# Output projection and MLP gate/up on the fp32 weights as they land, in column tiles, with sixteen ring slots

### What is the reference?

```python
y = jnp.concatenate([from_heads(a), mlstm_output(hm, o, g_hn)], axis=-1) @ w_out      # 2048 x 2048
x = layer_norm(ALPHA * x + mod[..., 2, :] * y, ln1_g, ln1_b)
h = modulate(x, mod, 3)
gu = h @ w_up                                            # 2048 x 11264
gate = dwconv_centred(gu[..., :D_FF], conv_w, conv_b)    # needs one neighbour token on each side
f = (jax.nn.silu(gate) * gu[..., D_FF:]) @ w_down        # 5632 x 2048
x = layer_norm(ALPHA * x + mod[..., 5, :] * f, ln2_g, ln2_b)
```

### Which lines change?

The rounding and the remainder of stream units are gone. Output, gate and up units are multiplied in fp32 as they land. The 64 own tokens are a stationary of 64 columns, with two column blocks of the unit (or, in the MLP, two contraction blocks) going to the two halves of the output partitions; the first 32 rows, which hold the two halo tokens, are a second, 32-column product for output and gate, four blocks of the unit going to the four quarters of the partitions. The pieces are folded together later by small matmuls with `fold` and with `V_FOLD4`. The freed room makes 16 ring slots from the start, in plain rotation, and several first fills are issued at other points. The residual join works on 128 rows; `turn_gate` has eight matmuls for four; the second affine of the layer norm moves from GpSimd to VectorE.

```diff
-SLOTS = [4, 12, 20, 152, 124, 140, 92, 84, 164, 36]
-HI = 3
-NSLOT = len(SLOTS) - 1
-JOIN = KT + NSLOT
+SLOTS = [4, 12, 20, 152, 116.75, 132.75, 140.75, 160, 168, 28, 84, 92, 100, 108, 44, 124.75]
+NSLOT = len(SLOTS)
+SLOT_OF = [n % NSLOT for n in range(NW)]
-STREAM_BESIDE = [6, 8, 10]
+STREAM_BESIDE = {9: 3, 10: 5, 11: 7}
+HALO = 32
...
             def fetch_stream(n):
-                if SLOT_BEFORE[n] is not None:
-                    sp.wait_ge(unit_done, SLOT_BEFORE[n] + 1)
-                elif n == JOIN:
-                    sp.wait_ge(lvar_ready, 1)
+                if n >= NSLOT:
+                    sp.wait_ge(unit_done, n - NSLOT + 1)
                 elif n == 3:
                     sp.wait_ge(dve_ada_done, IN_STREAM * KT)
                 elif n == 4:
-                    sp.wait_ge(q_done, 1)
-                    sp.wait_ge(k_done, 1)
-                elif n == 7:
-                    sp.wait_ge(y_done, 2)
-                elif n == 8:
-                    sp.wait_ge(w_turned, ML_HEADS)
-                elif n > 4:
-                    sp.wait_ge(s_done, ML_HEADS)
+                    sp.wait_ge(ctx_done, 2 * KVK)
+                elif n in (5, 6):
+                    sp.wait_ge(q_done, n - 2)
+                    sp.wait_ge(k_done, n - 2)
+                elif n in (7, 8):
+                    sp.wait_ge(w_turned, ML_HEADS)
+                elif n == 9:
+                    sp.wait_ge(dve_ada_done, ADA_PARTS * KT)
+                    sp.wait_ge(row_sent, 48)
+                elif n in (10, 11):
+                    sp.wait_ge(y_done, 2)
+                elif n in (12, 13, 14):
+                    sp.wait_ge(g_done, KT)
+                elif n == 15:
+                    sp.wait_ge(v_done, 1)
...
             fetch_wv(1)
+            for n in range(5, 9):
+                fetch_stream(n)
             for k in range(2, KT):
...
-            def s_hi_part(n):
-                act.wait_ge(ring_in[SLOT_OF[n]], 16 * SLOT_FILL[n])
-                if n >= HI:
-                    act.wait_ge(unit_done, n - HI + 1)
-                for cols in pieces(n):
-                    nc.scalar.activation(s_hi[:, n % HI, cols], ring[SLOT_OF[n]][:, cols], ACT.Copy).then_inc(s_hi_ready, 1)
...
-            def s_lo_part(n):
-                for c, cols in enumerate(pieces(n)):
-                    dve.wait_ge(s_hi_ready, piece_count(n) + 1 + c)
-                    nc.vector.tensor_tensor(ring_lo[SLOT_OF[n]][:, cols], ring[SLOT_OF[n]][:, cols],
-                                            s_hi[:, n % HI, cols].bitcast(F32), ALU.subtract).then_inc(s_lo_ready, 1)
...
+            def halo_part(bank, stationary, w, first, last):
+                for q in range(4):
+                    mm = nc.tensor.matmul(ps[q * HALO:(q + 1) * HALO, bank, :], stationary(q), w[:, q * 512:(q + 1) * 512],
+                                          start=first, stop=last)
+                return mm
...
             def out_unit(n):
-                if n % 4 == 0:
-                    pe.wait_ge(y_lo_ready, n // 4 + 1)
-                hi = s_hi[:, n % HI]
-                row_unit(n, [(y_hi[:, n, :], hi), (y_lo[:, n, :], hi), (y_hi[:, n, :], ring_lo[SLOT_OF[n]])], n == 0, n == KT - 1)
+                ring_wait(n)
+                w, first, last = ring[SLOT_OF[n]], n == 0, n == KT - 1
+                mm = halo_part(2, lambda q: y[:, n, 0:HALO], w, first, last)
...
+                for c in range(2):
+                    for r in range(2):
+                        cols = slice((2 * r + c) * 512, (2 * r + c + 1) * 512)
+                        mm = nc.tensor.matmul(ps[r * OWN:(r + 1) * OWN, c, :], y[:, n, NT - OWN:], w[:, cols], start=first,
+                                              stop=last)
...
             def mlp_unit(n):
                 j, s = divmod(n - GATE0, 8)
-                pe.wait_ge(s_lo_ready, piece_count(n + 1))
...
-                    if s < 4:
-                        mm = passes(ps[:, j % 2, :], n, cols, [(x_st[:, k, 0:NT], s_hi[:, n % HI]), (x_lo[:, k, :], s_hi[:, n % HI]),
-                                                               (x_st[:, k, 0:NT], ring_lo[SLOT_OF[n]])], k == 0, k == KT - 1)
-                    else:
-                        mm = passes(ps[:, 2 + j % 2, :], n, cols, [(x_st[:, k, 2:], s_hi[:, n % HI]), (x_st[:, k, 2:NT], ring_lo[SLOT_OF[n]])],
-                                    k == 0, k == KT - 1)
+                ring_wait(n)
+                w, first, last, k = ring[SLOT_OF[n]], s % 4 == 0, s % 4 == 3, 4 * (s % 4)
+                bank = j % 2 + 2 * (s // 4)
+                for e in range(4):
+                    r = e % 2
+                    mm = nc.tensor.matmul(ps[r * OWN:(r + 1) * OWN, bank, :], x1[:, k + e, NT - OWN:],
+                                          w[:, e * 512:(e + 1) * 512], start=first and e < 2, stop=last and e >= 2)
+                if s < 4:
...
+                    mm = halo_part(4 + j % 2, lambda q: x1[:, k + q, 0:HALO], w, first, last)
                 mm.then_inc(unit_done, 1)
```

More of the change, by code:

```diff
@@ L186 @@
 NW = len(STREAM)
-SLOTS = [4, 12, 20, 152, 124, 140, 92, 84, 164, 36]
-HI = 3
-NSLOT = len(SLOTS) - 1
-JOIN = KT + NSLOT
[L193 to L204, removed]
+SLOTS = [4, 12, 20, 152, 116.75, 132.75, 140.75, 160, 168, 28, 84, 92, 100, 108, 44, 124.75]
+NSLOT = len(SLOTS)
+SLOT_OF = [n % NSLOT for n in range(NW)]
+SLOT_FILL = [n // NSLOT + 1 for n in range(NW)]
 GATE0 = KT
@@ L244 @@
     "w_uv": [P, KVK, HEADS * VD], "w_m": [P, 2, ML_HEADS, 2, P], "w_v": [KT, P, ML_INNER],
-    "stream": [NW, P, D], "ln": [4, D], "fold": [P, NT + OWN],
+    "stream": [NW, P, D], "ln": [4, D], "fold": [P, NT + OWN + NT],
     "x_own": [NT, D], "xT_own": [P, KT, NT], "rot_own": [ROPE, 2, NT], "own": [P, LB, NT], "mask": [D_LO, 2, TOK],
-    "valid": [NT, NP], "order": [NT, NT],
+    "valid": [NT, NP],
 }
@@ L360, in build_program @@
     ring = [at(f"ring{i}", [P, D], kb) for i, kb in enumerate(SLOTS)]
-    ring_lo = [at(f"ring_lo{i}", [P, D], kb, F32R) for i, kb in enumerate(SLOTS)]
-    s_hi = at("s_hi", [P, HI, D], 100, F32R)
-    shift_r = at("shift_r", [NT, D], 28)
     res = at("res", [NT, D], 36)
[L365 to L373, removed]
+    nrm = at("nrm", [NT, D], 36)
+    gate1 = at("gate1", [P, D // 2], 52)
+    gate1h = at("gate1h", [P, 512], 203)
+    x1m = at("x1m", [NT, D], 58)
+    scale2 = at("scale2", [NT, D], 66)
+    shift2 = at("shift2", [NT, D], 74)
+    gain_r = at("gain_r", [NT, D], 66)
+    shift_r = at("shift_r", [NT, D], 74)
+    x1 = at("x1", [P, KT, NT], 198.8125)
+    fold = at("fold_s", [P, NT + OWN + NT], 176)
     valid = at("valid_s", [NT, NP], 179)
-    order = at("order_s", [NT, NT], 177.25)
     lstat = at("lstat", [NT, 4, 6], 177.75)
@@ L380, in build_program @@
     h_all = at("h_all", [P, FC, OWN], 52)
[L381 to L389, removed]
+    gsb = at("gsb", [P, 512], 185)
+    hsb = at("hsb", [P, 512], 187)
+    usb = at("usb", [P, 512], 189)
+    conv = at("conv", [P, 4, OWN], 63)
+    conv_b = at("conv_b", [P, 4, OWN], 64)
+    conv_c = at("conv_c", [P, 4, OWN], 65)
+    act_out = at("act_out", [P, 4, OWN], 82.25)
+    gT = at("gT", [P, 4 * NT], 191)
+    upT = at("upT", [P, 4, OWN], 192.0625)
+    gate2 = at("gate2", [P, D // 2], 203)
+    down_sb = at("down_sb", [P, D // 2], 185)
     ps = stack.enter_context(nc.psum_tensor("ps", [P, 8, 512], F32))
@@ L395, in build_program @@
     const_in, small_in = sem("const_in"), sem("small_in")
-    ada_in = [sem(f"ada_in{s}") for s in range(4)]
+    ada_in = [sem(f"ada_ring_in{s}") for s in range(4)]
     ada_used, rows_kept, mod_turned, mod_ready = sem("ada_used"), sem("rows_kept"), sem("mod_turned"), sem("mod_ready")
@@ L604, in _ @@
                 fetch_wv(k)
-                if k in STREAM_BESIDE:
-                    fetch_stream(5 + STREAM_BESIDE.index(k))
-            for n in range(5 + len(STREAM_BESIDE), NSLOT):
+                for n in STREAM_BESIDE:
+                    if STREAM_BESIDE[n] == k:
+                        fetch_stream(n)
+            sp.wait_ge(g_done, KT)
+            sp.dma_start(res[:], io["x_own"]).then_inc(res_in, 16)
+            for n in (12, 13, 14):
                 fetch_stream(n)
-            sp.wait_ge(g_done, KT)
-            sp.dma_start(res[:], io["x_own"]).then_inc(rows_in, 16)
-            sp.wait_ge(v_done, 1)
+            for dst, name in [(fold, "fold"), (valid, "valid"), (spread, "spread")]:
+                sp.dma_start(dst[:], io[name]).then_inc(fold_in, 16)
+            fetch_stream(15)
             sp.wait_ge(row_sent, 48)
-            for dst, m in [(gate1, 0), (shift2, 1), (scale2, 2)]:
+            sp.wait_ge(halo_zeroed, 1)
+            for r in range(2):
+                src = mod_d[0, 2 * r:2 * r + 2].rearrange("a m -> (a m)")
+                sp.dma_start(gate1[r * OWN:(r + 1) * OWN, :], src.partition_broadcast(OWN)).then_inc(rows_in, 16)
+            for c in range(4):
```

(146 more changed lines are left out.)

169 lines of the change are left out of this document (66 added, 103 removed).

### What does the profiler show before the change?

The page is one execution under the profiler, slowest core; times in us unless marked ns, Lnnn a source line. Parts: engine busy times, 40 slices in busy tenths (PEclk is TensorE's granted clock), DMA queues, the critical chain, the costliest instruction groups (busy, mean ns, idle before and its releaser), DMA issues.

```text
span 1066.1 us, 12375 instructions; the slowest of 8 cores (1054.3 to 1066.1 us)
## 1 busy us (share of the span) xinstructions
PE 891.8 (84%) x4184; PEld 553.9 (52%) x4184; DVE 605.0 (57%) x603; ACT 376.3 (35%) x403; POOL 207.3 (19%) x213
## 2 busy tenths in 40 slices
PE   3498899689999795898998897999798999777665
PEld 0255566456667772375786554655455565422211
DVE  0233247967667583768655857777978887400003
ACT  0223134222221222224322653777477777300000
POOL 0000001111212120121000000245854444510000
PEclk9698899788898897889999886899999999899998
DMA  8999969988999899774386986999899999999993
GB/s 272 334 335 344 332 216 291 281 271 267 328 314 336 305 326 331 229 273 159 119 297 227 292 315 181 341 341 347 311 337 327 329 339 340 345 338 339 344 341 130
DMA packets 60369, 315.10 MB, mean 296 GB/s; under 512 B 7296, under 2 KB 8040, under 8 KB 35972
## 3 DMA queue, kind: packets, MB, share of 16 engines
q1 hardware_dynamic: 41876, 247.20, 69.1%
q0 software_dynamic: 18432, 67.12, 19.2%
HBM read 313.67 MB, written 0.57 MB: 295 GB/s over the span
## 4 chain that ended last, share of the span: by engine, by line
PE 45%; DMA 29%; DVE 12%; issue 6%; ACT 5%; POOL 2%; DVEq 0%; SPq 0%; POOLq 0%; ACTq 0%
PE ps L1920 16%; DMA ring<-stream 12%; DMA wada<-ada 8%; DMA raw<-z_w 5%; DVE ring_lo L1392 5%; PE ps L1541 3%; PE ps L1576 3%; PE ps L1594 3%; PE ps L1550 2%; ACT s_hi L954 2%; PE ps L1904 2%; DVE dve_acc L1151 2%; PE ps L1539 2%; DMA late_w<-ada 2%; PE ps L1575 2%
## 5 line engine op out<-in xcount | busy, mean ns | idle before, releaser
L1392 DVE TENSOR_TENSOR ring_lo<-ring,s_hi 128x2048 fp32r<-128x2048 f32 (+1 forms) x107 | 250.8, 2368 | 62.8 <-ACT s_hi L954 62.6
L954 ACT ACTIVATE s_hi<-ring 128x2048 fp32r<-128x2048 f32 (+1 forms) x107 | 197.8, 1862 | 77.9 <-PE ps L1920 64.1
L1920 PE MATMUL ps<-s_hi,x_st 128*128 128x512 f32 (+1 forms) x352 | 146.4, 422 | 26.9 <-DVE ring_lo L1392 26.9
L1920 PE MATMUL ps<-ring_lo,x_st 128*64 128x512 f32 (+1 forms) x352 | 142.0, 414 | 0.0
L1151 DVE SCALAR_TENSOR_TENSOR dve_acc<-dve_w,cT_s,dve_acc 128x1024 f32<-128x1024 f32 x90 | 115.4, 1282 | 24.2 <-DMA dve_w<-ada 18.5
L653 POOL DMA_DIRECT2D dve_w<-ada x96 | 51.1, 533 | 340.7 <-DVE dve_acc L1151 177.9
L2024 PE MATMUL ps<-ring,h_all 128*64 128x512 f32 x352 | 83.2, 600 | 32.3 <-DMA ring<-stream 31.2
L1057 DVE TENSOR_TENSOR w_lo<-raw,w_hi 128x1024 fp32r<-128x1024 f32 x22 | 26.9, 1223 | 144.1 <-ACT w_hi L736 144.1
L1920 PEld LDWEIGHTS ps<-s_hi,x_st 128*128 128x128 f32 (+1 forms) x352 | 61.5, 175 | 73.7 <-issue 44.4
L671 POOL TENSOR_TENSOR conv<-gT,vecs 128x256 f32<-128x256 f32 x11 | 24.2, 2199 | 291.0 <-ACT gT L1001 291.0
L736 ACT ACTIVATE w_hi<-raw 128x1024 fp32r<-128x1024 f32 x22 | 23.3, 1059 | 162.3 <-DMA raw<-z_w 162.3
(11 more groups left out here) (279 smaller groups left out, 1568.6 us busy)
## 6 DMA issues: line engine op xcount, KB each, us to landing
ring<-stream SPq DMA_DIRECT2D x148, 1024.0 KB, 18.0
dve_w<-ada POOLq DMA_DIRECT2D x96, 512.0 KB, 7.6
wada<-ada SPq DMA_DIRECT2D x32, 1024.0 KB, 16.2
raw<-z_w SPq DMA_DIRECT2D x54, 512.0 KB, 8.7
late_w<-ada POOLq DMA_DIRECT2D x32, 512.0 KB, 5.6
wv<-w_v SPq DMA_DIRECT2D x16, 512.0 KB, 5.0
xT_s<-xT SPq DMA_DIRECT2D x4, 1536.0 KB, 18.6
xnat_s<-xnat SPq DMA_DIRECT2D x16, 384.0 KB, 7.8
```

Of the source, the lines that this page charges most:

```text
L954: nc.scalar.activation(s_hi[:, n % HI, cols], ring[SLOT_OF[n]][:, cols], ACT.Copy).then_inc(s_hi_ready, 1)
L1392: nc.vector.tensor_tensor(ring_lo[SLOT_OF[n]][:, cols], ring[SLOT_OF[n]][:, cols], s_hi[:, n % HI, cols].bitcast(F32), ALU.subtract).then_ ...
L1920: mm = nc.tensor.matmul(dst[0:rows, :], lhs, w[:, cols], start=first and p == 0, stop=last and p == len(stationary) - 1)
```

### How long did it take before?

| what | value |
|---|---|
| time, median of 3 runs | 1069.75 us (1068.03 to 1072.51) |
| profiled execution: span of the slowest core | 1066.1 us (cores 1054.3 to 1066.1) |
| TensorE busy | 891.8 us, 84% |
| VectorE, ScalarE, GpSimd busy | 605.0, 376.3, 207.3 us |
| stream remainders on VectorE (L1392) | 250.8 us |
| stream roundings on ScalarE (L954) | 197.8 us |
| three-pass stream matmuls (L1920) | 146.4 + 142.0 + 71.5 us |
| HBM read | 313.67 MB, 295 GB/s over the span |
| stream units | 148 of 1 MB, 18.0 us from issue to landing |

### What happened to the run time?

Change in run time: -1.7%.

The changed kernel took 1052.53 us (median of 4 runs, 1051.88 to 1054.68), the kernel before 1070.76 us (4 runs). The ratio is 0.9828 with an interval of 0.9805 to 0.9851: 18.2 us, or 1.7%, faster. The prediction was 1047 us, with 1032 to 1063 us as its range. Times and ratios leave out executions in which the cores of one die ran at a lower granted clock and took over 1% longer, and each ratio is to runs of the kernel before made beside it.

What follows compares the result with a forecast made beforehand. The prediction took the weight stream to bound the kernel from the MLP on. Seven and a half more units landed, at 3.07 us each, would save 23 us: 1069.75 - 23 = 1047 us, range 1032 to 1063 us.

Steps and rivals of the forecast that it cites:

- The stream bounds the kernel from the MLP on: From the MLP on, the DMA engines are full at 341 GB/s, 3.07 us for a unit of 1.05 MB.
- The rounding work goes, but little of it is on the path: In the MLP, ScalarE's and VectorE's rounding disappears, but eight units took 23.4 us before, already under the transfers' 24.6 us.
- The gain is the six further slots, with the early gap taking more of the first twelve units: Ahead of the MLP, all 16 slots refill during the projection; about 36 units landed by 675 us, about 29 before.
- the early gap: Ahead of the stream, DMA engines nearly empty at 80 GB/s, said to be with every slot full and nothing being multiplied.
- The sum: Whole kernel: 1069.75 us before, less 23 us for the units landed earlier, gives 1047 us.
- seven and a half units of 3.07 us are 23 us: Stream's lead at 675 us: seven and a half more units landed than before, at 3.07 us each, saving 23 us.
- the last tail: At the kernel's end, held equal to before, as was the layer norm; no change in time counted.
- The projection ends when it did: Projection ahead of the MLP: expected to end when it did before, with the MLP starting at 658 us.
- TensorE stays just under the transfers: In the MLP, eight units take TensorE 20.4 us, near 23 with the turns, against 24.6 us for eight to land.
- The way to slower: MLP gate units: halo products not side by side cost 2.1 us more each, 92 us for 44; near 1110 us, held unlikely.

### Why was the prediction right, and where it was off?

**The main cause.** The changed kernel is 18.2 us faster because its transfers stand idle for less time ahead of the MLP. By 675 us it had moved 197.3 MB, the kernel before 190.1 (mean of eight cores). From there on both move 338 GB/s until the end. 7.2 MB at 338 GB/s are 21 us. The last unit lands 20.0 us earlier (1025.9 for 1045.9 us). Over the profiled executions of six kernels, the mean span of the cores falls as those bytes rise, by about 2.6 us for a MB. Of the 7.2 MB, 5.4 were gained between 470 and 590 us, mostly because first fills of the ring are asked for earlier, and 2.5 in the projection and the layer norm, where sixteen slots keep transfers outstanding.

**"The stream bounds the kernel from the MLP on" was right.** With 33 of the 44 halo products of the MLP left out (the small products for the two neighbour tokens), TensorE was busy for 26 us less between 675 and 1000 us and the time kept its ratio of 0.983 to the kernel before (0.977 to 0.989); the MLP's wait for landed weights rose from 12.3 to 35.2 us instead. By the mean spans of the cores, up to some 2 us may hang on TensorE's pace. The Trainium skill, HBM Reference, section Specifications (TRN2), puts the share of one core at about 358 GB/s when both cores of a pair stream. The traces here, with all cores streaming, show 338 GB/s over 325 us, a little below it.

**"The rounding work goes, but little of it is on the path" was right, and more so than expected.** The new arithmetic alone, with the ring and fill points of before, measured 1.0024 (0.9979 to 1.0069) against the kernel before, although it freed 250 us of VectorE and 187 us of ScalarE and began the turn into the MLP 5 us earlier. With a ring of nine or ten slots that stand full, an earlier start moved nothing that could be measured. The change of arithmetic pays by the room that it frees.

**"The gain is the six further slots, with the early gap taking more of the first twelve units" was right, and the two parts are about equal.** Sixteen slots with the first fills at late points gave 0.9921 (195.5 MB by 675 us); the fills moved forward gave the rest, down to 0.9828 (197.3 MB). That is about 11 us for the slots over the arithmetic alone, and 10 us for the fills. Each difference is uncertain by 4 to 6 us. The bytes from 470 to 675 us agree with two like parts: 50.3 MB with the arithmetic alone, 53.6 with the slots, 56.4 with both. The prediction put the idle transfers down to full slots with nothing being multiplied. That holds for the full slots around the layer norm, but not for the early gap: TensorE was busy for 15.7 of its 20 us (490 to 510, core 4 before), and of the nine units of the ring only five had been asked for, the fifth at 465 us and the sixth at 530 us (core 2); after, four more are asked for between 486 and 511 us. Early fills are worth more with the deep ring. With the old one they gave 0.9969 (0.9932 to 1.0007), 1.0 MB and 4 us of mean span, where with sixteen slots it is 2.8 MB and 9 us; they filled the old ring sooner, and the projection's stretch moved less for it (271 for 305 GB/s on core 6).

**The sum was too large by 5 us.** Its mis-sized term is "seven and a half units of 3.07 us are 23 us". The prediction's own counts, 36 units landed by 675 us and 29 before, differ by seven and not by seven and a half. Counted in the traces they are 35.9 and 30.0 (29.4 in the second trace of the kernel before), and the bytes, which hold units under way too, give 6.9 units. So 2 of the 5 us are a lead that was counted too large. At 338 GB/s the 7.2 MB are 21 us, and the last unit does land 20.0 us earlier. Another 1.3 us go in a term that the prediction held equal, the last tail: from the last landing to the end it takes 15.7 us before and 17.0 us after, and 16.9 us with the arithmetic alone, so the tail belongs to the new arithmetic. Why it is longer stays open, and so does the last 1.5 us or so.

**"The projection ends when it did" was off.** A unit of it takes 1.00 + 1.87 us after, and the MLP starts 7 us earlier (646.6 for 653.8 us, mean of the cores). With the old ring a start 5 us earlier brought nothing that could be measured; what it brings with sixteen slots no run isolates.

**"TensorE stays just under the transfers" was right, with 21.2 us for eight units where the sum had 23.** A halo product costs 1.00 us, where the sum took 1.3 as a bound, from a row of the kernel's first part (granted clock 0.89 in its first 220 us). The way to slower that the prediction named, halo products that don't run side by side, is refuted by the same number. In the chain of waits of the kernel after, core 2, eight instructions (four products of 512 results, two instructions each) of 66 columns, of 32 columns in four quarters, and of 64 columns in two halves:

```profile
616.90 3.58 PE ps L1886 x8
620.48 1.00 PE ps L1846 x8
621.48 1.87 PE ps L1863 x8
```

Four-way is 3.6 times as fast as one at a time, two-way 1.9 times, and changing between the widths costs nothing that shows. One at a time, a halo product would have cost 3.58 us, 2.6 more, where the prediction had 2.1. The Trainium skill, TensorE: Matmul & The Clock Gate, section Why this matters for your kernels, says that small products with outputs at different 32-partition places run at once, and gives 2.38 times for three of them; the trace agrees that they do, with 3.6 times for four.

### What carries over to other kernels?

Where a stream of weights sets the end, cost a change by the bytes that have moved when the transfers become full for good, in each stretch and on all cores; busy time freed on other engines, and even a consumer that starts 5 us earlier, brought nothing measurable here while the ring had nine or ten slots. Buffer room and early fills help each other: early fills into a small ring mostly fill it sooner, and a deep ring that is filled late leaves the gap ahead of it open. Column tiling lets a product of 64 or 32 fp32 columns run two or four abreast (1.9 and 3.6 times as fast here), which can make a three-pass split and its buffers unnecessary. And trace the kernel before twice: between two of its executions the bytes moved by 470 us differed by 1.0 MB and the granted clock by 0.03, as much as some of the effects that one would like to read.

### What did the runs show of the hardware?

The granted TensorE clock differs between executions of one kernel. Core 6 between 675 and 1000 us (engines' busy us with their instructions, then granted clock, DMA share, GB/s): the kernel before, the same kernel in its second trace, and the kernel after:

```profile
675.00:1000.00 325.00, 281.10 (x1219) 156.42 (x1219) 193.07 (x80) 168.54 (x134) 134.26 (x79) 0.95 0.99 339
```

```profile
675.00:1000.00 325.00, 274.90 (x1221) 152.68 (x1220) 194.52 (x81) 170.08 (x135) 137.53 (x79) 0.99 0.99 338
```

```profile
675.00:1000.00 325.00, 280.95 (x1452) 96.27 (x1448) 0.68 (x1) 31.24 (x74) 46.18 (x72) 1.00 1.00 339
```

The first pair of traces, before and after, would suggest that the change raised the grant from 0.95 to 1.00. The second trace of the kernel before has 0.99 with the same waits for VectorE (32.3 us on this core from 640 us on), so nearly all of that rise is not the change's. The lower grant brought no longer time either: 1061.6 us of mean span with it, 1062.8 without.

GpSimd's small operations of the MLP became faster with no change to them. From the page before; then its shortest, median and longest duration in that trace (ns, core 4), with the first and last start; and from the page after:

```profile
L671 POOL TENSOR_TENSOR conv<-gT,vecs 128x256 f32<-128x256 f32 x11 | 24.2, 2199 | 291.0 <-ACT gT L1001 291.0
```

```profile
L671 POOL TENSOR_TENSOR conv<-gT,vecs x11: 615/2395/2451, 686.1 to 931.3; 128x256 f32<-128x256 f32 x11
```

```profile
L659 POOL TENSOR_TENSOR conv<-gT,vecs 128x256 f32<-128x256 f32 x11 | 6.8, 616 | 300.0 <-ACT gT L960 300.0
```

The same multiplication took 2199 ns in the mean beside a VectorE that was busy for most of the stretch, and 616 ns beside one that was idle. Within the trace of the kernel before it is the same: the last of the eleven, at 931.3 us, when VectorE had no more remainders to write, took 615 ns. The arithmetic alone with the old ring has 616 ns too, so the ring has no part in it. ScalarE waited 5.9 us in all for it before, and no run shows that this cost time.
